# Transposing the solved 32x32 triangles by TensorE products, tile by tile, in a gated-DeltaNet scan

### What does this kernel compute?

```python
def _gated_delta(q, k, v, g, beta, s0):
    ...
    lmat = jnp.where(strict, jnp.einsum('...id,...jd->...ij', kb, kc) * decay, 0.0)
    eye = jnp.broadcast_to(jnp.eye(C, dtype=jnp.float32), lmat.shape)
    tmat = lax.linalg.triangular_solve(eye + lmat, eye, left_side=True, lower=True)
    u = tmat @ (vc * bc[..., None])
    w = tmat @ (kb * jnp.exp(gc)[..., None])
    ...
    def step(s, xs):
        q_, k_, u_, w_, g_, a_ = xs
        v_new = u_ - w_ @ s
        o = (q_ * jnp.exp(g_)[..., None]) @ s + a_ @ v_new
        g_last = g_[..., -1:]
        s = s * jnp.exp(g_last)[..., None] + jnp.einsum('bhcd,bhce->bhde', k_ * jnp.exp(g_last - g_)[..., None], v_new)
        return s, o
```

### What does the change do?

The untransposed copy of the triangles (`x11`) is no longer made by VectorE for four tiles at once. A new step, `level_turn`, makes it for one tile by 24 products of a 32x32 block of `lt` with the identity (8 heads, blocks 0 to 2), and ScalarE evicts them in three operations (`turn_out`) into one of two homes that alternate by tile. Each tile so has five level steps instead of four. The turn takes the place that the first level had in the loop, every other level moves one place back, and the last two levels both stand behind the outputs. VectorE loses the three transposes into `x11` in each batch, and the wait that stood before the second batch's write. Unchanged lines are cut.

```diff
         Mg, Xg = grid(M0), grid(X0)
-        x11 = cut(3072, 2048).rearrange("p (g t) -> p g t", g=HB * H)
+        x11 = [cut(3072 + n * 512, 512).rearrange("p (h t) -> p h t", h=H) for n in range(2)]
         Yb = cut(5120, 256)
...
         LAST = 4 * QT
+        LV = 5
 
...
 
-                def level_y32(t):
+                def level_turn(t):
 
...
                     else:
-                        pe.wait_ge(lv_ev, 4 * t)
+                        pe.wait_ge(lv_ev, LV * t)
+                    for h in range(H):
+                        for d in range(3):
+                            mm = pe.matmul(ps[blk(d), 6, h * B:(h + 1) * B], lt[blk(d), t, h, blk(d)], ident[blk(d), blk(d)])
+                    mm.then_inc(lv_mm, 1)
+
+                def level_y32(t):
+
+                    pe.wait_ge(lv_ev, LV * t + 1)
                     for h in range(H):
                         for d in (0, 2):
-                            mm = pe.matmul(ps[blk(d + 1), 5 + d // 2, h * B:(h + 1) * B], lt[blk(d), t, h, blk(d + 1)], x11[blk(d), t % HB * H + h, 0:B])
+                            mm = pe.matmul(ps[blk(d + 1), 5 + d // 2, h * B:(h + 1) * B], lt[blk(d), t, h, blk(d + 1)], x11[t % 2][blk(d), h, 0:B])
                     mm.then_inc(lv_mm, 1)
...
                 def level_x32(t):
 
-                    pe.wait_ge(lv_ev, 4 * t + 1)
+                    pe.wait_ge(lv_ev, LV * t + 2)
                     for h in range(H):
...
                 def level_y64(t):
 
-                    pe.wait_ge(lv_ev, 4 * t + 2)
+                    pe.wait_ge(lv_ev, LV * t + 3)
                     for h in range(H):
-                        mm = pe.matmul(ps[HD:P, 6, h * HD:(h + 1) * HD], lt[0:HD, t, h, HD:P], x11[0:HD, t % HB * H + h, :])
+                        mm = pe.matmul(ps[HD:P, 6, h * HD:(h + 1) * HD], lt[0:HD, t, h, HD:P], x11[t % 2][0:HD, h, :])
                     mm.then_inc(lv_mm, 1)
...
                 def level_x64(t):
 
-                    pe.wait_ge(lv_ev, 4 * t + 3)
+                    pe.wait_ge(lv_ev, LV * t + 4)
                     for h in range(H):
...
                 def solve(t):
 
-                    pe.wait_ge(lv_ev, 4 * t + 4)
+                    pe.wait_ge(lv_ev, LV * (t + 1))
                     pe.wait_ge(chain_ev, 4 * t + 1)
...
                 turn_ke(0)
+                level_turn(0)
                 level_y32(0)
...
                         turn_ke(t + 1)
-                        level_y32(t + 1)
+                        level_turn(t + 1)
                     solve(t)
                     if more:
-                        level_x32(t + 1)
+                        level_y32(t + 1)
                     state(t)
                     if more:
-                        level_y64(t + 1)
+                        level_x32(t + 1)
                     outputs(t)
                     if more:
+                        level_y64(t + 1)
+                    if more:
                         level_x64(t + 1)
...
                 pe.wait_ge(smp_kb, 3)
-                pe.wait_ge(lv_ev, LAST)
+                pe.wait_ge(lv_ev, LV * QT)
                 for h in range(H):
...
 
+                def turn_out(t):
+                    act.wait_ge(lv_mm, LV * t + 1)
+                    for d, at in ((0, 0), (1, B), (2, 0)):
+                        x = act.activation(x11[t % 2][blk(d), :, at:at + B], ps[blk(d), 6, 0:H * B].rearrange("p (h c) -> p h c", h=H), ACT.Copy)
+                    x.then_inc(lv_ev, 1)
+
                 def y32_out(t):
-                    act.wait_ge(lv_mm, 4 * t + 1)
+                    act.wait_ge(lv_mm, LV * t + 2)
                     for d in (0, 2):
...
                 def x32_out(t):
-                    act.wait_ge(lv_mm, 4 * t + 2)
+                    act.wait_ge(lv_mm, LV * t + 3)
                     eight = lambda b, bank: ps[blk(b), bank, 0:H * B].rearrange("p (h c) -> p h c", h=H)
-                    act.activation(x11[blk(1), t % HB * H:(t % HB + 1) * H, 0:B], eight(1, 7), ACT.Copy)
+                    act.activation(x11[t % 2][blk(1), :, 0:B], eight(1, 7), ACT.Copy)
                     act.activation(lt[blk(0), t, :, blk(1)], eight(0, 7), ACT.Copy)
...
                 def y64_out(t):
-                    act.wait_ge(lv_mm, 4 * t + 3)
+                    act.wait_ge(lv_mm, LV * t + 4)
                     act.activation(y64[HD:P], heads(ps[HD:P, 6, :]), ACT.Copy).then_inc(lv_ev, 1)
...
                 def x64_out(t):
-                    act.wait_ge(lv_mm, 4 * t + 4)
+                    act.wait_ge(lv_mm, LV * t + 5)
                     act.activation(lt[0:HD, t, :, HD:P], heads(ps[0:HD, 7, :]), ACT.Copy).then_inc(lv_ev, 1)
...
                 def chain(t, n, pairs_of):
...
                 ke_out(0)
+                turn_out(0)
                 y32_out(0)
...
                         ke_out(t + 1)
-                        y32_out(t + 1)
+                        turn_out(t + 1)
                     chain(t, 2, [(vn, V)])
                     if more:
-                        x32_out(t + 1)
+                        y32_out(t + 1)
                     chain(t, 3, [(S[pair_rows[h2], :, h2 * HD:(h2 + 1) * HD], SB[pair_rows[h2], 0:NJ * HD].rearrange("p (j e) -> p j e", j=NJ)) for h2 in range(2)])
                     if more:
-                        y64_out(t + 1)
+                        x32_out(t + 1)
                     chain(t, 4, [(og[:, t, :], O)])
                     if more:
+                        y64_out(t + 1)
                         x64_out(t + 1)
...
                         link(dve.memset(Xg, 0.0))
-                        link(dve.memset(x11[0:B, :, B:2 * B], 0.0))
+                        for x in x11:
+                            link(dve.memset(x[0:B, :, B:2 * B], 0.0))
                         settle()
...
                     settle()
-                    if b:
-                        dve.wait_ge(lv_mm, 4 * HB)
                     for d in range(4):
                         link(dve.transpose(lt[blk(d), tiles, :, blk(d)].rearrange("p a h t -> p t (a h)"), Xg[blk(d)]))
-                    for d, at in ((0, 0), (1, B), (2, 0)):
-                        link(dve.transpose(x11[blk(d), :, at:at + B].rearrange("p g t -> p t g"), Xg[blk(d)].rearrange("p i c -> p c i")))
                     settle()
```

More of the change, by code:

```diff
@@ L1483, in _ @@
                         turn_ke(t + 1)
-                        level_y32(t + 1)
+                        level_turn(t + 1)
                     solve(t)
                     if more:
-                        level_x32(t + 1)
+                        level_y32(t + 1)
                     state(t)
                     if more:
+                        level_x32(t + 1)
+                    outputs(t)
+                    if more:
                         level_y64(t + 1)
-                    outputs(t)
                     if more:
```

### What does the profiler show before the change?

How to read it: one execution, slowest core, us unless ns; L and a number is a source line. 1 busy time by engine, 2 the same in 40 slices (tenths; PEclk the granted TensorE clock), 3 DMA queues, 4 the chain that set the end, 5 groups by cost and what they waited for, 6 DMA issues and landing times. The chain is left out here.

```text
span 1801.0 us, 21382 instructions
## 1 busy us (share of the span) xinstructions
PE 1543.1 (86%) x8268; PEld 986.5 (55%) x8268; DVE 594.6 (33%) x1207; ACT 385.1 (21%) x851; POOL 222.7 (12%) x353
## 2 busy tenths in 40 slices
PE   6999999578887865899997660879699999999998
PEld 3555669345554533566665550768466666665442
DVE  4110001355554422004366589830441011011233
ACT  4000100455554411101213430423010000000010
POOL 0000000243332332000000220322100000000000
PEclk9999999589999976999998785878699999999999
DMA  9202410240000043111001020002114000000111
GB/s 400 102 0 70 135 57 2 65 161 1 1 2 1 1 142 114 51 47 43 27 24 4 17 106 0 25 24 51 41 54 163 36 35 35 35 35 0 47 70 53
DMA packets 58075, 102.66 MB, mean 57 GB/s; under 512 B 18540, under 2 KB 44533, under 8 KB 53566
## 3 DMA queue, kind: packets, MB, share of 16 engines
q1 hardware_dynamic: 54958, 91.79, 15.1%
q0 software_dynamic: 1824, 5.25, 0.9%
q10 hardware_dynamic: 1200, 4.33, 0.6%
HBM read 88.76 MB, written 16.75 MB: 59 GB/s over the span
## 5 line engine op out<-in xcount | busy, mean ns | idle before, releaser
L47 PE MATMUL ogP<-hT,ow 128*128 128x352 f32 x768 | 232.7, 463 | 10.8 <-DMA oo<-in_w_o 10.8
L47 PE MATMUL gfP<-hT,gw 128*128 128x352 f32 x768 | 229.4, 462 | 5.7 <-DMA gw<-in_w_feat 5.7
L47 PEld LDWEIGHTS ogP<-hT,ow 128*128 128x128 f32 x768 | 147.4, 192 | 94.7 <-DMA oo<-in_w_o 12.3
L47 PEld LDWEIGHTS gfP<-hT,gw 128*128 128x128 f32 x768 | 146.6, 191 | 87.3 <-DMA gw<-in_w_feat 5.9
L47 PE MATMUL frontP<-hT,w 128*128 128x352 f32 x384 | 113.9, 459 | 0.0
L201 PE MATMUL tokP<-xc,hT 128*128 128x404 f32 (+1 forms) x288 | 100.8, 512 | 3.2 <-ACT hT L236 3.2
L47 PEld LDWEIGHTS frontP<-hT,w 128*128 128x128 f32 x384 | 72.9, 190 | 41.1 <-issue 0.7
L795 PE MATMUL sP<-zbT,qT 64*128 64x512 f32 (+3 forms) x384 | 80.6, 527 | 14.3 <-DVE nm L902 10.3
L1913 ACT ACTIVATE sg<-ogP 128x1056 f32<-128x1056 f32 x16 | 16.8, 1051 | 328.3 <-PE ogP L47 328.3
L201 PEld LDWEIGHTS tokP<-xc,hT 128*128 128x128 f32 (+1 forms) x288 | 53.0, 185 | 50.5 <-issue 14.1
L821 PE MATMUL poP<-ppT,kvt 128*64 128x256 f32 x528 | 75.5, 408 | 0.0
(11 more groups left out here) (385 smaller groups left out, 2175.6 us busy)
## 6 DMA issues: line engine op xcount, KB each, us to landing
xc<-in_w_ada SPq DMA_DIRECT2D x4, 2048.0 KB, 19.6
xc<-in_cmp_pool SPq DMA_DIRECT2D x64, 128.0 KB, 2.0
gw<-in_w_feat SPq DMA_DIRECT2D x7, 1024.0 KB, 5.0
ow<-in_w_gm SPq DMA_DIRECT2D x7, 1024.0 KB, 4.9
hT<-in_xT SPq DMA_DIRECT2D x4, 1056.0 KB, 8.1
w<-in_w_feat SPq DMA_DIRECT2D x4, 1024.0 KB, 11.1
at_scratch<-region SPq DMA_DIRECT2D x8, 512.0 KB, 2.8
atr<-at_scratch SPq DMA_DIRECT2D x8, 512.0 KB, 3.3
```

Source lines behind the costliest of these rows:

```text
L47: mm = pe.matmul(out[:, b, 0:TB], w[:, k, ft * P:(ft + 1) * P], x[:, k, b * TB:(b + 1) * TB], start=(k == 0), stop=(k == KT - 1))
```

### How fast was the old version?

| What | Value |
|---|---|
| Time, median of 3 runs | 1796.01 us (1792.42 to 1796.77) |
| The profiled execution: its time, its span | 1802.72 us, 1801.0 us |
| TensorE products, busy | 1543.1 us, 86% of the span |
| TensorE weight loads, busy | 986.5 us, 55% |
| VectorE, busy | 594.6 us, 33% |
| ScalarE, busy | 385.1 us, 21% |
| GpSimd, busy | 222.7 us, 12% |
| Mean granted TensorE clock | 0.91 |

### Did it help?

The edit saved 1.0% of the run time.

The changed kernel takes 1776.05 us in the median (1774.45 to 1786.00), against 1796.71 us (1792.42 to 1802.49) for the kernel before, timed beside it. The ratio is 0.9900, with a 95% interval of 0.9873 to 0.9927: some 18 us less, 13 to 23. The span of the profiled execution fell from 1801.0 to 1780.5 us; both profiled executions, of 1802.72 and 1782.35 us, took some 6 us more than their kernels' medians.

What follows compares the result with a forecast made beforehand. The prediction took TensorE's two waits in the scan for VectorE's triangles as the path. Savings of 24.9 us less 14.8 us of added work gave 10.1 us net, 1786.5 us, range 1777 to 1796.

Steps and rivals of the forecast that it cites:

- The first batch: Before tile 0 in the scan: without its three VectorE turns the batch ends 6.5 us earlier.
- The second batch: Before tile 4: ends near 1166.5 us, over 10 us before TensorE asks, so the 10.56 us wait vanishes.
- The clock behind the wait: Tile after the wait before tile 4: without the idle stretch the clock stays up, another 7.8 us saved.
- The cost of the new products: Tile loop: 2.9 us added before tile 0 and 1.7 us for each of seven later tiles, 14.8 us in all.
- The two last levels behind the outputs: Each later tile: no product between them, so TensorE idles 0.9 us for the half-level eviction.
- The way to the other side: Tile loop: new idle gaps slow two more tiles, 7.8 us each, about 1807 us; slower by over 0.3%: chance 0.08.

### Why the prediction had the direction and the mechanism, and half of the gain

**The main cause.** The change removed the wait of VectorE's second batch for the levels of tile 3, which VectorE had needed only because one home held the copies of four tiles. With it went 10.56 us in which TensorE idled before tile 4, and 7.8 us that the next tile lost at a mean granted clock of 0.55, together 18.3 us. The first batch ends 6.6 us earlier, and the new products cost 9.3 us. That makes 15.6 of the 18.0 us between the two profiles; the other 2.4 are the clock at other places. With the second batch's copy in a home of its own and every turn still on VectorE, the kernel took 0.9931 of the time before (0.9908 to 0.9954); with the gap that was left filled by products as well, it took 0.9924 (0.9894 to 0.9953), and in its profile the scan from the first transposes to the last output took 126.59 us, against 145.97 before and 127.93 in the changed kernel. The wait put back alone into the changed kernel took back some 8 of its 18 us. The TensorE products are thus one way to lift the wait, not the source of the gain. But lifting the wait by them did not by itself pay: with VectorE's turns of both batches made again beside them, and no wait before tile 4, the kernel took 0.9988 of the time before (0.9970 to 1.0007). The cost of the products and the late first batch take back a good part; why the clock took back the rest is open (below).

**The first batch.** The prediction took 6.5 us for the three turns ahead of tile 0; the stretch to the first small product became 6.59 us shorter, 7.78 us instead of 14.37. That step held.

**The second batch.** The prediction had it end over 10 us before TensorE asks for it, and the wait of 10.56 us vanish. It ended at 1166.1 us, TensorE asked at about 1175, and no wait is left: the vanishing held, with 9 us to spare instead of over 10. That the second batch's own turns are off the path then was shown by making them again: 0.9875 of the time before (0.9850 to 0.9900), against 0.9900 without them.

**The clock behind the wait.** The prediction gave 7.8 us back because TensorE would no longer idle there. The rows of nine traces agree on it; the round behind is cut from the first product behind the wait, or from the eviction of `keT` beside it, and takes 12.6 to 12.9 us at the full clock with four levels and 13.6 with five:

| Kernel | Wait before tile 4, us | Round behind it, us | Granted clock |
|---|---|---|---|
| Before | 10.56 | 20.46 | 0.55 |
| Changed, the wait put back | 3.97 | 22.23 | 0.54 |
| Before, second home for the copy | 2.18 | 19.65 | 0.57 |
| Before, ten products in the wait | 2.17 | 19.76 | 0.57 |
| Before, thirteen products in the wait | none | 12.90 | 1.00 |
| Second home and four products | none | 12.90 | 1.00 |
| Changed | none | 13.61 | 1.00 |
| Changed, the second batch's turns made again | none | 13.61 | 1.00 |
| Changed, both batches' turns made again | none | 13.61 | 1.00 |

Filling the whole wait with useless products made the kernel before 11 us faster. So the step held, and shorter waits brought the clock down as well. The Trainium skill, "TensorE: Matmul & The Clock Gate", under "HAM oscillation — how this bites in real kernels", describes TensorE falling back to the low clock when it waits between bursts of work; the trace agrees, with 20.46 us for the round behind the wait against 12.62 us.

**The cost of the new products: mis-sized.** The prediction added 14.8 us, 2.9 before tile 0 and 1.7 for each of seven tiles. Measured were 2.34 us before tile 0 and 0.99 for each round at the full clock (13.61 against 12.62), 9.3 us in all, 5.5 less. All its terms were too large. The turn was given 1.5 times the length of a 16-product level, but its 24 products of 32x32 took 1.07 us where 16 took 1.06 at the low clock, and 0.70 against 0.69 at the full one. The three blocks of a head lie on different rows and columns of the array; by these lengths they run side by side, and it is the eight heads that count. In a tile the turn was to cost 0.4 us, but from the right side to the state update it is 7.45 us now and was 7.44. The Trainium skill says under "Part 3: Packing small matmuls — row/col tiling" of the same page that products in distinct row and column groups run concurrently; the trace agrees with these 0.70 and 0.69 us. And moving a level of 64x64 products out from between the state update and the outputs gave time back: from the state update to the outputs it is 1.34 us now and was 2.18, of which 0.42 us was a wait for the eviction ahead of that level, a wait that the prediction left out. The two last levels behind the outputs cost the rest: from the outputs to the next right side 4.82 us instead of 3.00, of which 0.68 us is the new wait for the eviction between them (0.9 was predicted). The two together are 0.98 us a tile, where the prediction had 1.3.

**Clock elsewhere: not in the sum.** The kernel before also lost 4.8 us in the round from 1221.78 to 1239.18 us, and 0.7 at the start, and the changed one lost 3.1 us at the end of its loop. This made 2.4 us more gain. With the 5.5 us of the mis-sized cost it is the 7.9 us between the forecast gain of 10.1 us and the 18.0 us that the two traces show for this stretch. The median of 1776.05 us lies 0.95 us below the low end of the range given, 1777, and the interval of the ratio, 13 to 23 us of gain, does not reach the predicted 10. Put on the 1796.01 us from which the prediction was worked out, the ratio of 0.9900 gives 1778 us, just inside the range. That the time came so near the edge is the 5.5 us of the mis-sized cost, and 2.4 us of luck.

**The way to the other side.** It was that the new gaps would let the clock fall in the loop. In the changed kernel's profile they did not: with 0.68 us idle between the last two levels of each tile, six rounds in a row took 13.61 us each, at a granted clock of 1.00. That they never do is not shown. At the end of this loop the clock fell (0.84), and with VectorE's turns made again, in both batches or in the second alone, rounds with the same short gaps ran at 0.80. The kernel before, without these gaps, had such a round too: 17.40 us at 0.71, from 1221.78 us.

**Open.** The clock also fell in rounds with no gap beyond those of their neighbours. With the turns of both batches made again the kernel lost some 16 us, of which 5.9 are the later start of the first product; in the profile, that of its fastest execution, three rounds took 16.82, 16.79 and 15.22 us instead of 13.61, at 0.80, 0.80 and 0.89, and the rest ran in full. So the falls of the clock without a wait can be worth as much as the one behind the wait. The delay of the start and these falls came together, but why those rounds and not others was not found, and the start was not delayed in any other way. Of the 18 us between the two profiles, about 8 are work and waits, about 8 are the clock behind the wait, and about 2 hang on where such falls happened to lie in these two executions.

### What carries over to other kernels?

When two engines take turns on a buffer that holds several tiles, look first at the wait that the buffer forces and at the clock of the stretch behind it: here the wait and the slow round behind it were 18.3 us, while the work whose removal the change was about was 6.6 us on the path and brought 9.3 us of other work. A short idle stretch of TensorE can cost more than its length, so the last of it is worth closing: in the profiles the round with the wait went from 30.96 to 21.79 us when the wait was cut from 10.56 to 2.18 us, and to 16.23 us when useless products filled the last 2.18 us too. The median of the times went from 1786.90 to 1782.52 us with that filling, a difference that the times alone do not settle. Small products on different blocks of the array are counted here by groups that run side by side, not one by one: 24 on three blocks took 0.70 us and 16 on two blocks 0.69. And a gain of this size is to be read against the clock's falls elsewhere: they made 2.4 us of this one, and 8.0 us were lost to them in three rounds where VectorE's turns were made again in both batches.

### What did the runs show of the hardware that was not expected?

- A wait of only 2.17 or 2.18 us before tile 4 was followed by a round at 0.57 of the full clock, 19.7 us long, nearly the same as behind 10.56 us of waiting (20.46 us at 0.55). Six rounds of the changed kernel with a wait of 0.68 us each ran at 1.00.
- 24 products of 32x32 on three diagonal blocks took 0.70 us, and 16 on two blocks 0.69 us; at the low clock 1.07 and 1.06 us.
- In several traces the clock fell to 1.2 GHz within the busy loop, for about half a round, at places that differ from profile to profile: a round of 13.61 us at 1.00 took 16.8 us at 0.80, and from 1149 to 1153 us in one of them the granted clock was 0.50. Ten timed executions of the kernel with both batches' turns made again lay between 1792.36 and 1799.51 us, seven of the changed kernel between 1774.45 and 1786.00 us.
